# All four quarters of the low halves of the weights on VectorE instead of two on VectorE and two on GpSimd

## The chip, the cores and the metric

The kernel runs on one core of one Trainium2 chip. The metric is the device time of one execution of the whole program, in microseconds. The kernel before was run three times: 3681.49 us in the median, from 3681.25 to 3684.7 us.

## The reference, cut to what matters

The program is one inference step of a decoder layer for 256 prompt tokens and 8 sample tokens (264 columns together): sparse attention and a gated delta network, an output projection, and a mixture of small experts (PEER). The parts that matter here are products of big float32 weights with activations:

```python
mixed = (g_nsa * jnp.einsum('bte,ed->btd', o_nsa, P['w_br_a'])
         + g_dn * jnp.einsum('bte,ed->btd', o_dn, P['w_br_b']))
x = x + gt1 * jnp.einsum('btd,de->bte', mixed, P['w_out'])
...
qh = jnp.einsum('td,hdk->thk', xb, P['w_peer_q'])
...
act = jax.nn.gelu(jnp.einsum('thkd,td->thk', P['w_peer_u'][eidx], xb))
return jnp.einsum('thk,thkd->td', wts * act, P['w_peer_v'][eidx])
```

The kernel does not gather experts by token. It multiplies all 16384 experts with all tokens and weights them by a routing matrix that is zero where an expert was not chosen.

## The kernel before

**Tiles.** A weight tile is 128 partitions x 4096 float32 (2 MB). The tiles come one after the other into a ring of four slots (`ring`). A quarter is 1024 columns of a tile.

**Three passes.** Two stretches of the program make a product in three TensorE passes of a faster type (`three_pass`, L891 to L893): the high half of the weights by the high half of the activations, the low half of the weights by the high half of the activations, and the high half of the weights by the low half of the activations. For this each tile is split. ScalarE copies the four quarters into a high half (`wd_hi` at L1288 for dense tiles, `w_hi` at L1398 for expert tiles; two buffers, called parts 0 and 1). The low half is the tile minus its high half, and is written over the tile in the ring (`w_lo`). Quarters 0 and 1 of every low half are made by VectorE, by `dense_rest` (L1791) and `lo_part` (which calls `lo_chunk`, L1902). Quarters 2 and 3 are made by GpSimd, at L490 for the dense tiles and L483 for the expert tiles. GpSimd does nothing else in these stretches. TensorE waits for both before it begins a tile.

**Dense tiles.** 24 tiles: 8 of `w_br`, 8 of `w_out`, 8 of `w_peer_q`, 96 matmuls each. VectorE works in a written order: it takes the results of tile n out of PSUM, then calls `dense_rest` for tile n+2. Before the first tile it splits the activations (L1784) and then tiles 0 and 1. Before the expert tiles it does the same with `h2_lo` (L1902 too) and the first three expert tiles.

**Expert tiles.** There are 64 groups of 256 experts. For groups 20 to 63 ("pair stretch") TensorE does alternately a values tile of one group (`expert_values`, 96 matmuls with `act_hi` and `act_lo`) and a score tile of a later one (`expert_scores`, 96 matmuls with `h_hi` and `h_lo`). The scores of groups 0 to 19 are computed earlier, beside the routing, so the last 20 tiles are values tiles alone ("values-only stretch"; it begins in effect with the last two values tiles of the pair stretch, which have no score tile between them). A score tile and a values tile each wait for the whole low half of their own tile.

A values tile fills PSUM in eight groups of 12 matmuls, into two pairs of banks in turn. After each group VectorE adds the pair to an accumulator (L1930, "sum m", m from 0 to 7); group m may begin when sum m-2 is done (`acc_added`). The order of VectorE's work in a values tile is written by `expert_sum`, which calls a function `beside(m)` after sum m. In `splitting`, `beside` makes quarters 0 and 1 of the low half of the **next** tile on TensorE after sums 1 and 4. In the pair stretch that next tile is a score tile, and after the eight sums VectorE makes the quarters of the following values tile and then its activations (`late_act`: L1912 multiplies by the routing, L1913 copies the high half, L1914 subtracts). In the values-only stretch the activations are made after sum 2 (`then`). Sum 7 waits until TensorE has ended the values tile (`slot_used`). One sequence of VectorE's instructions, in order, no other engine in between:

```python
for m in range(8):
    if m < 7:
        dve.wait_ge(S["acc_mm"], 7 * g + m + 1)
    else:
        dve.wait_ge(slot_used[s], use + 2)
    ...
    dve.tensor_tensor(dst, dst, psum[:, v:v + 2, 0:NT], ALU.add).then_inc(S["acc_added"], 1)
    beside(m)
```

**Queues.** The ring loads and the routing loads are issued by SyncE (L284, L432, L461), which waits on TensorE's `slot_used`. GpSimd issues no DMA. ScalarE starts the high half of a tile when the part that it overwrites is free, which is when TensorE has ended the tile before the one now running.

Of the kernel before, what the change touches and what calls it, by code (L numbers as in the profile page):

```python
# [22 lines left out]
ALU = mybir.AluOpType  # L23
# [34 lines left out]
SLOTS = 4  # L58
SLOT = KT * 256
# [9 lines left out]
N_DENSE = 24  # L69
# [4 lines left out]
N_EARLY = 20  # L74
N_LATE = N_GROUP - N_EARLY
# [30 lines left out]
def build_program(nc, I, O):  # L106
    with ExitStack() as ctx:
        def sb(name, shape, dt=F32):
            return ctx.enter_context(nc.sbuf_tensor(name, shape, dt))

        def sem(name):
            return ctx.enter_context(nc.semaphore(name))
# [4 lines left out]
        ring = sb("ring", [P, SLOTS, SLOT])  # L117
# [100 lines left out]
        def overlay(name, tensor, column, shape):  # L218

            return nc.alloc_sbuf_tensor_at(name, shape, F32R, offset=nc.lookup_mloc(tensor).addr + 4 * column)  # L220
# [4 lines left out]
        w_hi = overlay("w_hi", arena, 7392, [P, 2, SLOT])  # L225
        h2_hi = overlay("h2_hi", arena, 7392 + 2 * SLOT, [P, KT, NT])
        w_lo = overlay("w_lo", ring, 0, [P, SLOTS, SLOT])
# [9 lines left out]
        def dense_hi(part, c):  # L237

            return quarter_hi[0][:, c, :] if part == 0 else quarter_hi[1 + c // 2][:, c % 2, :]
# [21 lines left out]
            s2_mm s2_ready s2_stored z_silu smp_rows smp_kq smp_mm smp_evac smp_vn smp_diag smp_outer  # L261
            smp_new smp_stored dn_out o_top o_split x_again br_done x1_done keys_in pq_evac key_mm scores_in best_sub best_exp
            chosen chosen_turned chosen_evac onehot route_mm route_free route_evac route_stored
            route_in0 route_in1 split_hi split_lo split_lo2 act_chain gelu_early gelu_stored0 gelu_stored1 expert_gelu expert_act acc_mm acc_added y_ready""".split()
        S = {n: sem(n) for n in names}

        def slot_kt(s):
# [206 lines left out]
        @block.gpsimd  # L474
        def _(pool):
            pool.memset(gateS[:], 0.0).then_inc(S["consts_set"], 1)

            def lo_half(s, part, split):

                for c in (2, 3):  # L480
                    r = slice(c * SLOT // 4, (c + 1) * SLOT // 4)
                    pool.wait_ge(S["split_hi"], 4 * (split + 1 + N_DENSE) + c + 1)
                    pool.tensor_tensor(w_lo[:, s, r], ring[:, s, r], w_hi[:, part, r], ALU.subtract).then_inc(S["split_lo2"], 1)  # L483

            for q in range(N_DENSE):
                s = q % 4
                for c in (2, 3):
                    r = slice(c * SLOT // 4, (c + 1) * SLOT // 4)
                    pool.wait_ge(S["split_hi"], 4 * q + c + 1)
                    pool.tensor_tensor(w_lo[:, s, r], ring[:, s, r], dense_hi(q % 2, c), ALU.subtract).then_inc(S["split_lo2"], 1)  # L490
            lo_half(0, 0, 0)
            lo_half(2, 1, 1)
            with pool.Fori(0, N_LATE // 2 - 1) as i:
                for n, (s, part) in enumerate(((1, 0), (0, 1), (3, 0), (2, 1))):
                    lo_half(s, part, 4 * i + n + 2)
            lo_half(1, 0, 2 * N_LATE - 2)
            lo_half(3, 1, 2 * N_LATE - 1)
            with pool.Fori(0, N_EARLY // 4) as i:
                for s in range(SLOTS):
                    lo_half(s, s % 2, 4 * i + s + 2 * N_LATE)  # L500

        @block.tensor
        def _(pe):
# [70 lines left out]
            for n, (t0, count, _) in enumerate(NORM_GROUPS):  # L574
                head_sum(n, count)
# [89 lines left out]
            for q in range(4):  # L665
# [11 lines left out]
                for j in range(4):  # L677
                    b, g, r = j // G, j % G, slice(32 * j, 32 * j + 32)
# [11 lines left out]
                for a in range(13):  # L690
                    lo = (a * P if a < 4 else 512 if a == 4 else NC0 + 512 + (a - 5) * P)
                    n = NC0 if a == 4 else P
# [3 lines left out]
                for j in range(4):  # L696
                    b, g, r = j // G, j % G, slice(32 * j, 32 * j + 32)
                    for a in range(13):
                        n = NC0 if a == 4 else P
# [37 lines left out]
            for hb in range(2):  # L737
# [6 lines left out]
                for v, tile in ((0, T_DNK), (2, T_DNQ)):  # L744
                    for a in range(8):
                        h, r = 4 * hb + a // 2, slice(a % 2 * P, (a % 2 + 1) * P)
# [24 lines left out]
            for n in range(6):  # L771
# [8 lines left out]
                s, part = 2 + n // 3, n % 3 * 2  # L780
# [108 lines left out]
            def three_pass(out, w, w_top, x, x_top, start, stop):  # L889

                pe.matmul(out, w_top, x_top, start=start, stop=False)  # L891
                pe.matmul(out, w, x_top, start=False, stop=False)  # L892
                return pe.matmul(out, w_top, x, start=False, stop=stop)  # L893
# [4 lines left out]
                return w_lo[:, q % 4, k * 256 + j * P:k * 256 + (j + 1) * P], top  # L898

            def split_done(q):  # L900
                pe.wait_ge(S["split_lo"], 2 * q + 2)
                pe.wait_ge(S["split_lo2"], 2 * q + 2)

            pe.wait_ge(S["o_split"], 4)
            for n in range(8):
# [100 lines left out]

            def expert_scores(b, part, split, g):

                pe.wait_ge(S["split_lo"], 2 * (split + N_DENSE) + 6)
                pe.wait_ge(S["split_lo2"], 2 * (split + N_DENSE) + 2)  # L1010

                pe.wait_ge(S["expert_gelu"], g + 1)
                top, rest = (ap.rearrange("p (k n) -> p k n", k=KT) for ap in (w_hi[:, part], w_lo[:, 2 * b]))
                for j in range(2):
                    for k in range(KT):
                        c = slice(j * P, (j + 1) * P)
                        mm = three_pass(bank[2 * b + j][:, 0:NT], rest[:, k, c], top[:, k, c], h2_lo[:, k, :], h2_hi[:, k, :],
                                        k == 0, k == KT - 1)
                mm.then_inc(slot_used[2 * b], 1)

            def expert_values(b, s, part, split, g):

                pe.wait_ge(S["split_lo"], 2 * (split + N_DENSE) + 6)
                pe.wait_ge(S["split_lo2"], 2 * (split + N_DENSE) + 2)
                pe.wait_ge(S["expert_act"], g + 1)
                for d in range(KT):
                    if d % 2 == 0:

                        pe.wait_ge(S["acc_added"], 8 * g + d // 2 + 1)
                    for j in range(2):  # L1030
                        c = slice(j * D + d * P, j * D + (d + 1) * P)
                        mm = three_pass(bank[4 + d % 4][:, 0:NT], w_lo[:, s, c], w_hi[:, part, c], act_lo[:, b, j, :], act_hi[:, b, j, :],
                                        j == 0, j == 1)
                    if d % 2 == 1:
                        mm.then_inc(slot_used[s] if d == KT - 1 else S["acc_mm"], 1)
# [15 lines left out]
        def _(act):  # L1051
# [55 lines left out]
            for n, (t0, count, _) in enumerate(NORM_GROUPS):  # L1107
                head_square(n, t0, count)
                if n:
                    head_std(n - 1, NORM_GROUPS[n - 1][1], 1.0 / P)  # L1110
# [313 lines left out]
        def _(dve):  # L1424
# [79 lines left out]
            for v, w in enumerate(("wck", "wcv")):  # L1504
# [4 lines left out]
                c = CK[:, v, :, :, 1:1 + N_CMP].rearrange("p b g n -> p (b g) n")  # L1509
# [10 lines left out]
            c = CK[:, 0, :, :, 1:1 + N_CMP].rearrange("p b g n -> p (b g) n")  # L1520
# [66 lines left out]
            for u in range(2 * H):  # L1587
                if u + 1 < 2 * H:
                    unit_max(u + 1)
                h, a, n = u // 2, u % 2, P * (u % 2 + 1)  # L1590
                f, s = sm1[:, u % 2, 1, :], SB[u % 3]
# [56 lines left out]
            for c in range(2):  # L1648
                r = slice(c * P, (c + 1) * P)
                ins = dve.tensor_tensor_scan(rowsG[:, r], ones[0:H, :], rows2[:, 0, r], 0.0, ALU.mult, ALU.add)  # L1650
            ins.then_inc(S["g_rows"], 1)
            for n in range(5, 9):
                t0 = T_DNQ + 4 * (n - 5)
                dve.wait_ge(S["hn_std"], n + 1)
                r = rs[n % 2]
# [98 lines left out]
            for n in range(9):  # L1754
# [6 lines left out]
                if n:  # L1761
                    m = n - 1
# [22 lines left out]

            def dense_rest(q):

                for c in range(2):
                    r = slice(c * SLOT // 4, (c + 1) * SLOT // 4)
                    dve.wait_ge(S["split_hi"], 4 * q + c + 1)  # L1790
                    dve.tensor_tensor(w_lo[:, q % 4, r], ring[:, q % 4, r], dense_hi(q % 2, c), ALU.subtract).then_inc(S["split_lo"], 1)  # L1791
# [107 lines left out]
            def lo_chunk(dst, src, top, count):  # L1899

                dve.wait_ge(S["split_hi"], count)
                dve.tensor_tensor(dst, src, top, ALU.subtract).then_inc(S["split_lo"], 1)  # L1902

            def lo_part(s, part, split, c):
                r = slice(c * SLOT // 4, (c + 1) * SLOT // 4)
                lo_chunk(w_lo[:, s, r], ring[:, s, r], w_hi[:, part, r], 4 * (split + 1 + N_DENSE) + c + 1)
# [9 lines left out]
            def late_act(b, i, g):  # L1916
                dve.wait_ge(S["expert_gelu"], g + 3)
                expert_act(b, i + 1, g)
# [14 lines left out]
            def splitting(s, part, split, then=None):  # L1933

                def beside(m):
                    if m in (1, 4):
                        lo_part(s, part, split, m // 3)
                    if m == 2 and then:
                        then()
                return beside  # L1940
# [1 line left out]
            for k in range(0, KT, 4):  # L1942
                lo_chunk(h2_lo[:, k:k + 4, :], hT[:, k:k + 4, :], h2_hi[:, k:k + 4, :], 4 * N_DENSE + k // 4 + 1)
            for s, part, split in ((0, 0, 0), (2, 1, 1), (1, 0, 2)):
                for c in range(2):
                    lo_part(s, part, split, c)
            late_act(0, 0, 0)
            with dve.Fori(0, N_LATE // 2 - 1) as i:
                for m in range(2):

                    expert_sum(2 * m + 1, i + 39, 2 * i + m, splitting(2 * m, 1, 4 * i + 2 * m + 3))
                    for c in range(2):
                        lo_part(3 - 2 * m, 0, 4 * i + 2 * m + 4, c)
                    late_act(1 - m, i + m, 2 * i + m + 1)
            expert_sum(1, V_USE - 1, N_LATE - 2, splitting(3, 1, 2 * N_LATE - 1, lambda: late_act(1, N_LATE // 2 - 1, N_LATE - 1)))
# [161 lines left out]
```

## Time and profile before

| what | before |
|---|---|
| median of three runs | 3681.49 us |
| profiled execution, span from first to last instruction | 3681.6 us |
| TensorE (matmul) busy | 3085.9 us (84%) |
| VectorE busy | 1966.3 us (53%) |
| ScalarE busy | 864.9 us (23%) |
| GpSimd busy | 741.3 us (20%) |
| mean granted TensorE clock | 0.915 of full speed |

The profile is of one execution; its own time is the span, 3681.6 us, and the runs' median stands 0.1 us below it. A busy share is an average over stages: the dense tiles take about 320 us from 1450 us on, the expert tiles the last 1490 us. What the change is worth is read from those stages and from the waits in them.

### The profile page before, as it was taken

How to read it: one execution, taken by the hardware profiler on the slowest of the kernel's cores; microseconds unless marked ns; L12 is line 12 of the kernel's file. 1: busy time of each engine (PE TensorE's matmuls, PEld its weight loads, DVE VectorE, ACT ScalarE, POOL GpSimd, SP SyncE). 2: the span in 40 equal slices, each digit the busy share in tenths (PEclk: the TensorE clock that was granted, in tenths of full speed). 3: DMA queues.
4: the chain of work that ended last, by engine and by line, in shares of the span. 5: the costliest groups of instructions: out<-in, count | busy, mean ns of one | idle time of the engine just before them, and what ended most of it. 6: DMA issues, size and time to landing. Idle time of an engine off the chain costs nothing.

```text
span 3681.6 us, 52628 instructions
## 1 busy us (share of the span) xinstructions
PE 3085.9 (84%) x20823; PEld 2785.5 (76%) x20823; DVE 1966.3 (53%) x2951; ACT 864.9 (23%) x1156; POOL 741.3 (20%) x269
## 2 busy tenths in 40 slices
PE   5889975845678897998999869999999999997786
PEld 2667754733566686998888759999999999997776
DVE  0344337411623203732598536767666776677776
ACT  1000012411211211333104323333333333332221
POOL 0000000000000002442000014444444444443332
PEclk8999987976786898998999989999999999999998
DMA  9466753133120666543342664444444544434443
GB/s 403 179 248 224 276 198 125 47 124 122 50 95 29 251 253 273 189 178 133 140 163 96 200 174 171 175 185 171 168 171 172 190 171 168 173 144 166 150 147 112
DMA packets 140227, 626.37 MB, mean 170 GB/s; under 512 B 18918, under 2 KB 84838, under 8 KB 106726
## 3 DMA queue, kind: packets, MB, share of 16 engines
q1 hardware_dynamic: 137254, 619.66, 45.3%
q10 hardware_dynamic: 2880, 5.41, 0.4%
q8 instruction: 66, 1.08, 0.1%
q14 instruction: 27, 0.22, 0.0%
HBM read 593.22 MB, written 40.18 MB: 172 GB/s over the span
## 4 chain that ended last, share of the span: by engine, by line
PE 67%; DVE 16%; DMA 7%; issue 6%; SPq 2%; ACT 1%; DVEq 1%; ACTq 0%
PE psum L891 13%; PE psum L893 13%; PE psum L892 13%; PE psum L531 12%; PE psum L973 6%; DMA ring<-in_w_ada 2%; DMA route_w<-arena 2%; DVE w_lo L1902 2%; DVE arena L1930 2%; PE psum L511 2%; DVE arena L1912 1%; DMA ring<-in_w_in 1%; PE psum L997 1%; DVE xT L1466 1%; DVE CK L1467 1%
## 5 line engine op out<-in xcount | busy, mean ns | idle before, releaser
L483 POOL TENSOR_TENSOR w_lo<-ring,w_hi 128x1024 fp32r<-128x1024 f32 x216 | 611.5, 2852 | 1283.4 <-ACT w_hi L1398 1283.4
L891 PE MATMUL psum<-act_hi,w_hi 128*128 128x264 f32 x2048 | 612.5, 299 | 135.2 <-DVE arena L1930 135.2
L531 PE MATMUL psum<-hT,ring 128*128 128x264 f32 x2560 | 599.7, 397 | 71.7 <-DMA ring<-in_w_in 36.0
L531 PEld LDWEIGHTS psum<-hT,ring 128*128 128x128 f32 x2560 | 497.6, 196 | 169.1 <-issue 71.8
L892 PE MATMUL psum<-act_hi,w_lo 128*128 128x264 f32 x2048 | 604.4, 295 | 0.0
L893 PE MATMUL psum<-act_lo,w_hi 128*128 128x264 f32 x2048 | 604.4, 295 | 0.0
L1398 ACT ACTIVATE w_hi<-ring 128x1024 fp32r<-128x1024 f32 x432 | 421.1, 1048 | 661.7 <-PE psum L893 661.7
L1930 DVE TENSOR_TENSOR arena<-arena,psum 128x528 f32<-128x528 f32 x512 | 353.8, 701 | 404.3 <-PE psum L893 403.8
L891 PEld LDWEIGHTS psum<-act_hi,w_hi 128*128 128x128 f32 x2048 | 407.5, 199 | 153.1 <-DVE arena L1930 153.1
L490 POOL TENSOR_TENSOR w_lo<-ring,wd_hi 128x1024 fp32r<-128x1024 f32 x48 | 129.4, 2718 | 1621.5 <-ACT wd_hi L1288 1621.5
L891 PE MATMUL psum<-h_hi,w_hi 128*128 128x264 f32 x1408 | 403.1, 286 | 31.4 <-DVE w_lo L1902 31.4
L892 PEld LDWEIGHTS psum<-act_hi,w_lo 128*128 128x128 f32 x2048 | 408.1, 199 | 0.0
L893 PEld LDWEIGHTS psum<-act_lo,w_hi 128*128 128x128 f32 x2048 | 407.7, 199 | 0.0
L893 PE MATMUL psum<-h_lo,w_hi 128*128 128x264 f32 x1408 | 403.1, 286 | 0.0
L892 PE MATMUL psum<-h_hi,w_lo 128*128 128x264 f32 x1408 | 400.5, 284 | 0.0
L1902 DVE TENSOR_TENSOR w_lo<-ring,w_hi 128x1024 fp32r<-128x1024 f32 x216 | 378.6, 1770 | 28.5 <-ACT w_hi L1398 28.5
L1434 DVE TENSOR_TENSOR adaT<-psum,params 128x18 f32 x48 | 8.5, 177 | 548.3 <-PE psum L520 548.3
L973 PE MATMUL psum<-hT,ring 128*128 128x264 f32 x1280 | 293.6, 389 | 2.7 <-ACT arena L1325 2.0
L891 PEld LDWEIGHTS psum<-h_hi,w_hi 128*128 128x128 f32 x1408 | 266.1, 189 | 31.8 <-issue 31.8
L973 PEld LDWEIGHTS psum<-hT,ring 128*128 128x128 f32 x1280 | 242.4, 192 | 43.2 <-ACT arena L1325 2.2
L892 PEld LDWEIGHTS psum<-h_hi,w_lo 128*128 128x128 f32 x1408 | 266.2, 189 | 0.0
L893 PEld LDWEIGHTS psum<-h_lo,w_hi 128*128 128x128 f32 x1408 | 264.9, 188 | 0.0
(396 smaller groups left out, 3989.7 us busy)
## 6 DMA issues: line engine op xcount, KB each, us to landing
ring<-in_w_peer_u SPq DMA_DIRECT2D x64, 2048.0 KB, 8.2
ring<-in_w_peer_v SPq DMA_DIRECT2D x64, 2048.0 KB, 8.2
ring<-in_w_ada SPq DMA_DIRECT2D x48, 2048.0 KB, 12.7
ring<-in_w_in SPq DMA_DIRECT2D x42, 2048.0 KB, 8.3
arena<-route_w SPq DMA_DIRECT2D x64, 264.0 KB, 8.1
ring<-in_cache_cmp SPq DMA_DIRECT2D x64, 256.0 KB, 3.3
ring<-in_cache_slc SPq DMA_DIRECT2D x64, 256.0 KB, 3.0
ring<-in_w_br SPq DMA_DIRECT2D x8, 2048.0 KB, 12.1
```

Of the source, the lines that this page charges most:

```text
L483: pool.tensor_tensor(w_lo[:, s, r], ring[:, s, r], w_hi[:, part, r], ALU.subtract).then_inc(S["split_lo2"], 1)
L490: pool.tensor_tensor(w_lo[:, s, r], ring[:, s, r], dense_hi(q % 2, c), ALU.subtract).then_inc(S["split_lo2"], 1)
L511: mm = pe.matmul(bank[4 + s % 2][g:g + 32, 0:256], cstat[:, k, :], w[:, k, :], start=(k < 4), stop=(k >= KT - 4), tile_position=(0, g))
L531: mm = pe.matmul(bank[b + j][:, 0:NT], w[:, k, j * P:(j + 1) * P], hT[:, k, :], start=(k == 0), stop=(k == KT - 1))
L891: pe.matmul(out, w_top, x_top, start=start, stop=False)
L892: pe.matmul(out, w, x_top, start=False, stop=False)
L893: return pe.matmul(out, w_top, x, start=False, stop=stop)
L973: mm = pe.matmul(bank[b + j][:, 0:NT], slot_kt(s)[:, k, j * P:(j + 1) * P], hT[:, k, :], start=(k == 0), stop=(k == KT - 1))
L997: mm = pe.matmul(bank[4 + b][:, t * P:(t + 1) * P], O2[:, b, t, :], O1[:, b, t, :], start=True, stop=True)
L1398: act.activation(w_hi[:, part, r], ring[:, s, r], ACT.Copy).then_inc(S["split_hi"], 1)
L1902: dve.tensor_tensor(dst, src, top, ALU.subtract).then_inc(S["split_lo"], 1)
L1930: dve.tensor_tensor(dst, dst, psum[:, v:v + 2, 0:NT], ALU.add).then_inc(S["acc_added"], 1)
```

## The change

The GpSimd program for the low halves is taken out, with its semaphore. VectorE makes all four quarters, in the same order of work, and TensorE waits for four quarters from VectorE. In a values tile the quarters of the next tile are made after sums 1, 3, 5 and 7 instead of after sums 1 and 4.

```diff
-            def lo_half(s, part, split):
-                for c in (2, 3):
-                    r = slice(c * SLOT // 4, (c + 1) * SLOT // 4)
-                    pool.wait_ge(S["split_hi"], 4 * (split + 1 + N_DENSE) + c + 1)
-                    pool.tensor_tensor(w_lo[:, s, r], ring[:, s, r], w_hi[:, part, r], ALU.subtract).then_inc(S["split_lo2"], 1)
-            for q in range(N_DENSE):
-                s = q % 4
-                for c in (2, 3):
...
-                    pool.tensor_tensor(w_lo[:, s, r], ring[:, s, r], dense_hi(q % 2, c), ALU.subtract).then_inc(S["split_lo2"], 1)
-            lo_half(0, 0, 0)
...
             def split_done(q):
-                pe.wait_ge(S["split_lo"], 2 * q + 2)
-                pe.wait_ge(S["split_lo2"], 2 * q + 2)
+                pe.wait_ge(S["split_lo"], 4 * q + 4)
...
             def expert_scores(b, part, split, g):
-                pe.wait_ge(S["split_lo"], 2 * (split + N_DENSE) + 6)
-                pe.wait_ge(S["split_lo2"], 2 * (split + N_DENSE) + 2)
+                pe.wait_ge(S["split_lo"], 4 * (split + N_DENSE) + 8)
...
             def expert_values(b, s, part, split, g):
-                pe.wait_ge(S["split_lo"], 2 * (split + N_DENSE) + 6)
-                pe.wait_ge(S["split_lo2"], 2 * (split + N_DENSE) + 2)
+                pe.wait_ge(S["split_lo"], 4 * (split + N_DENSE) + 8)
...
             def dense_rest(q):
-                for c in range(2):
+                for c in range(4):
...
             def splitting(s, part, split, then=None):
                 def beside(m):
-                    if m in (1, 4):
-                        lo_part(s, part, split, m // 3)
+                    if m % 2:
+                        lo_part(s, part, split, m // 2)
                     if m == 2 and then:
                         then()
...
             for s, part, split in ((0, 0, 0), (2, 1, 1), (1, 0, 2)):
-                for c in range(2):
+                for c in range(4):
                     lo_part(s, part, split, c)
...
                     expert_sum(2 * m + 1, i + 39, 2 * i + m, splitting(2 * m, 1, 4 * i + 2 * m + 3))
-                    for c in range(2):
+                    for c in range(4):
                         lo_part(3 - 2 * m, 0, 4 * i + 2 * m + 4, c)
```

## Rows read from the trace of the kernel before

**Rows 1.** Windows: length, busy PE, PEld, DVE, ACT, POOL; clock, DMA share, GB/s
```profile
2220.11:3296.31 1076.20, 1017.55 (x8066) 1008.71 (x8065) 749.08 (x630) 348.85 (x378) 472.90 (x168) 0.98 0.46 174
3296.31:3655.08 358.77, 282.17 (x2018) 273.17 (x2017) 267.41 (x272) 82.50 (x85) 120.00 (x42) 0.92 0.39 142
1449.52:1545.00 95.48, 95.48 (x768) 95.43 (x768) 73.19 (x51) 27.34 (x28) 42.53 (x15) 0.97 0.41 155
```

**Rows 2.** Instructions by line: ns min/median/max, first and last start, shapes
```profile
L1902 DVE TENSOR_TENSOR w_lo<-ring,w_hi x216: 1212/1224/3452, 2188.2 to 3649.6; 128x1024 fp32r<-128x1024 f32 x108
...
L1912 DVE TENSOR_TENSOR arena<-arena x64: 2251/2900/2910, 2212.4 to 3645.0; 128x528 f32<-128x528 f32 x64
...
L1913 DVE CAST act_hi<-arena x64: 434/2501/2520, 2215.3 to 3647.3; 128x528 fp32r<-128x528 f32 x64
...
L1914 DVE TENSOR_TENSOR act_lo<-arena,act_hi x64: 708/709/711, 2217.9 to 3647.8; 128x528 fp32r<-128x528 f32 x64
...
L1784 DVE TENSOR_TENSOR pr_lo<-arena,o_hi x4: 1250/1254/3404, 1435.8 to 1439.3; 128x1056 fp32r<-128x1056 f32 x4
```

**Rows 3.** Timeline of VectorE and GpSimd in one values tile: start, duration, instruction [idle before]
```profile
2838.35 0.70 DVE L1930 TENSOR_TENSOR arena<-arena,psum 128x528 f32<-128x528 f32 x1 [0.66 <-PE psum L893]
2838.97 3.45 DVE L1902 TENSOR_TENSOR w_lo<-ring,w_hi 128x1024 fp32r<-128x1024 f32 x1
2842.35 1.30 DVE L1930 TENSOR_TENSOR arena<-arena,psum 128x528 f32<-128x528 f32 x2
...
2850.77 0.71 DVE L1930 TENSOR_TENSOR arena<-arena,psum 128x528 f32<-128x528 f32 x1 [0.76 <-PE psum L893]
2851.92 2.36 DVE L1902 TENSOR_TENSOR w_lo<-ring,w_hi 128x1024 fp32r<-128x1024 f32 x2 [0.45 <-ACT w_hi L1398]
...
2838.95 5.71 POOL L483 TENSOR_TENSOR w_lo<-ring,w_hi 128x1024 fp32r<-128x1024 f32 x2 [6.73 <-ACT w_hi L1398]
```

**Rows 4.** Timeline of TensorE, pair stretch: first matmuls of tiles (act_hi values, h_hi scores), one restart
```profile
2784.99 0.28 PE L891 MATMUL psum<-act_hi,w_hi 128*128 128x264 f32 x1
...
2798.84 0.29 PE L891 MATMUL psum<-h_hi,w_hi 128*128 128x264 f32 x1
...
2810.59 0.28 PE L891 MATMUL psum<-act_hi,w_hi 128*128 128x264 f32 x1
...
2823.47 0.29 PE L891 MATMUL psum<-h_hi,w_hi 128*128 128x264 f32 x1
...
2835.22 0.28 PE L891 MATMUL psum<-act_hi,w_hi 128*128 128x264 f32 x1
...
2843.09 0.39 PE L891 MATMUL psum<-act_hi,w_hi 128*128 128x264 f32 x1 [1.84 <-DVE arena L1930]
...
2850.57 0.29 PE L891 MATMUL psum<-h_hi,w_hi 128*128 128x264 f32 x1
```

**Rows 5.** Timeline of TensorE, values-only stretch: the longer restart of two following tiles
```profile
3376.51 0.39 PE L891 MATMUL psum<-act_hi,w_hi 128*128 128x264 f32 x1 [2.28 <-DVE arena L1930]
...
3392.40 0.40 PE L891 MATMUL psum<-act_hi,w_hi 128*128 128x264 f32 x1 [2.28 <-DVE arena L1930]
```

**Rows 6.** Window just after a restart like that of rows 4; columns of rows 1
```profile
2229.20:2232.50 3.30, 3.30 (x17) 3.30 (x16) 1.84 (x2) 0.00 (x0) 0.35 (x1) 0.50 0.00 0
```

**Rows 7.** Timeline of TensorE and VectorE at the start of dense and expert tiles
```profile
1449.52 0.56 PE L891 MATMUL psum<-o_hi,wd_hi 128*128 128x264 f32 x1 [14.19 <-DVE w_lo L1791]
...
1435.78 6.92 DVE L1784 TENSOR_TENSOR pr_lo<-arena,o_hi 128x1056 fp32r<-128x1056 f32 x4
...
2194.91 0.56 PE L891 MATMUL psum<-h_hi,w_hi 128*128 128x264 f32 x1 [31.40 <-DVE w_lo L1902]
...
2181.39 6.85 DVE L1902 TENSOR_TENSOR h_lo<-hT,h_hi 128x1056 fp32r<-128x1056 f32 x4
```

**Rows 8.** Routing and activation loads of SyncE in the values-only stretch
```profile
DMA to landing us min/median/max: 2.6/2.8/3.5
```

**Rows 9.** Page, groups: the expert quarters on VectorE; busy us, mean ns | idle before
```profile
L1902 DVE TENSOR_TENSOR w_lo<-ring,w_hi 128x1024 fp32r<-128x1024 f32 x216 | 378.6, 1770 | 28.5 <-ACT w_hi L1398 28.5
```

More of the change, by code:

```diff
@@ L263, in build_program @@
             chosen chosen_turned chosen_evac onehot route_mm route_free route_evac route_stored
-            route_in0 route_in1 split_hi split_lo split_lo2 act_chain gelu_early gelu_stored0 gelu_stored1 expert_gelu expert_act acc_mm acc_added y_ready""".split()
+            route_in0 route_in1 split_hi split_lo act_chain gelu_early gelu_stored0 gelu_stored1 expert_gelu expert_act acc_mm acc_added y_ready""".split()
         S = {n: sem(n) for n in names}
@@ L476, in _ @@
             pool.memset(gateS[:], 0.0).then_inc(S["consts_set"], 1)
-            def lo_half(s, part, split):
-                for c in (2, 3):
-                    r = slice(c * SLOT // 4, (c + 1) * SLOT // 4)
-                    pool.wait_ge(S["split_hi"], 4 * (split + 1 + N_DENSE) + c + 1)
-                    pool.tensor_tensor(w_lo[:, s, r], ring[:, s, r], w_hi[:, part, r], ALU.subtract).then_inc(S["split_lo2"], 1)
-            for q in range(N_DENSE):
-                s = q % 4
-                for c in (2, 3):
-                    r = slice(c * SLOT // 4, (c + 1) * SLOT // 4)
-                    pool.wait_ge(S["split_hi"], 4 * q + c + 1)
-                    pool.tensor_tensor(w_lo[:, s, r], ring[:, s, r], dense_hi(q % 2, c), ALU.subtract).then_inc(S["split_lo2"], 1)
-            lo_half(0, 0, 0)
[L492 to L500, printed above, removed]
         @block.tensor
```

## The prediction, made before the changed kernel was run

> **What bounds the kernel now.** I read the page for the engines' totals, then the windows by stage, then the waits of TensorE in each stage, and last the timelines of VectorE, GpSimd and TensorE around those waits. In the dense tiles TensorE has no gap: 95.48 us busy in 95.48 us for eight tiles [rows 1]. In the two expert stretches it has: 1017.55 of 1076.20 us and 282.17 of 358.77 us [rows 1]. So the change is worth what it does to the gaps of the expert tiles, and to the two places where TensorE waits for a first low half [rows 7].
>
> The gaps come from VectorE. Alone, a quarter of a low half takes 1.22 us on it; at worst 3.45 us [rows 2]. The long ones stand beside a GpSimd quarter: in rows 3 the quarter of VectorE and the one of GpSimd begin together at 2838.95, and the sum that follows on VectorE begins only at 2842.35. Instructions with two operands in SBUF, or a copy there, are drawn out so (L1912 in the median to 2.90 us, where L1914 with the same shape takes 0.71; L1913 to 2.50 from 0.43 [rows 2]); the sums, which read PSUM, are not, at 0.70 us [rows 3]. A late sum 2 then holds TensorE for 1.84 us [rows 4].
>
> What a gap costs is read from tile starts [rows 4]. A tile without a gap takes 11.75 us (2823.47 to 2835.22), so a matmul starts every 0.122 us and a group of 12 takes 1.47. A values tile with the long gap takes 13.85 us (2784.99 to 2798.84), 2.10 more; one with the short gap of the other values tile 12.88 (2810.59 to 2823.47), 1.13 more; and some with the long gap take 15.35 (2835.22 to 2850.57). The last 1.50 us are the clock: after such a restart TensorE ran 3.30 us at 0.50, its 1.2 GHz level [rows 6]. How often? The 42 pairs of tiles took 1076.20 us [rows 1]; 42 x 23.50 for the tiles and 21 x (2.10 + 1.13) for the gaps leave 21.4 us, which is 14 times 1.50. So the clock fell after 14 of 21 long gaps, two in three, if none fell after a short one. In the values-only stretch, 21 tiles took 358.77 us, 17.08 each [rows 1]; the shorter kind takes 15.89 [rows 5], so the clock fell in about 0.8 of them.
>
> **The change, part by part.** *Prices.* A quarter alone takes 1.22 us; two in a row take 2.36, so the next starts 1.14 after the one before [rows 2, 3]. Two sums take 1.30, so a sum occupies 0.62 [rows 3]. Activations alone: 0.71 + 0.43 + 0.71 with their links, 1.84 until the next instruction. L1912 never ran alone (its minimum is 2.25), so its price is that of L1914, same shape; the other end is 2.25 [rows 2], kept for the range. GpSimd's quarters go, as many as VectorE's, and nothing else stands in its queue. SyncE's and ScalarE's work is not touched; they follow the tile ends.
>
> *Dense tiles: nothing, but a sooner start.* VectorE makes four quarters of 1.22 us per tile, 4.9 in all, for a tile that TensorE begins only after another whole tile of 11.75 us; and it has room, being busy 73.19 of 95.48 us even with the drawn-out rows [rows 1]. That running tile covers it; were the cover gone, the price would be two quarters, 2.4 us, x 24. Before the first tile the four L1784 take 6.92 us from 1435.78 [rows 7]; alone they take 1.25 each [rows 2], so the low half begins at 1440.46, lasts 3 x 1.14 + 1.22, and TensorE starts at 1445.15 rather than 1449.52: -4.4 us. Likewise before the expert tiles, from 2181.39: 2190.76 rather than 2194.91, -4.1 us. Together **-8.5 us**.
>
> *Pair stretch.* In a values tile VectorE now has, per two groups (2.94 us), two sums and a quarter: 2 x 0.62 + 1.14 = 2.38. It keeps up, so both old gaps go. But the last quarter is ordered behind sum 7, and sum 7 waits for the end of the very tile; the score tile waits for that quarter. A new gap stands at each values-to-scores step: the last matmul starts 0.12 before 2850.57 and sum 7 at 2850.77, 0.32 later [rows 3, 4]; the quarter begins 0.62 later and takes 1.22; TensorE follows 0.04 to 0.05 after (first sum of the pair at 2842.35 ends at 2843.05, restart 2843.09). That is 2.21 us from last matmul to first, 2.09 more than now, and 0.11 for the slow first matmul after a wait (0.39 against 0.28): **2.20 us**, at all 42 steps, where now 21 cost 2.10 and 21 cost 1.13. After the tile, VectorE makes four quarters and the activations of the next values tile, 6.4 us from 13.8 us on; that is needed 11.75 us after the score tile began and is covered.
>
> A pair then takes 23.50 + 2.20 = 25.70 us plus the clock. The gap is like the old long one, slightly longer, and that was followed by the low clock two times in three, which bounds the share from below; from above it is every time. I take the middle, 5/6: 26.95 us. Now a pair takes 1076.20 / 42 = 25.62. **+1.33 x 42 = +56 us.**
>
> *Values-only stretch.* From the first matmul at 0, sum 0 begins at 1.67 and each group is ready 1.47 later. Sum 1 at 3.14, quarter 0 at 3.76, sum 2 at 4.90, activations 5.52 to 7.36, sum 3, quarter 1 at 7.98, sum 4 at 9.12. Group 5 should begin at 7.34 but waits for sum 3's end, 8.06: 0.8 us; group 6 waits 0.2 us for sum 4. Sum 5 at 9.89, quarter 2, sum 6 at 11.65, sum 7 at 13.1, quarter 3 at 13.72, ended 14.94; the next tile starts at 15.0, with the slow first matmul 15.1. With L1912 at 2.25 it is about 1.5 more. The clock falls as now, 0.8 x 1.50, so 16.3 against 17.08: **-0.8 x 21 = -17 us**. The routing and activation loads start with the tile and land 2.8 us later [rows 8]; the activations begin at 5.5. That cover is thinner than now, but holds.
>
> Sum: -8.5 + 56 - 17 = **+30.5 us**, on the profiled execution's 3681.6, 0.1 above the runs' median: **3712 us**.
>
> **A rule against this sum.** The trace has the low clock after gaps of about 2 us, two times in three [rows 1, 4, 6]. The Trainium skill, TensorE: Matmul & The Clock Gate, in the section "HAM oscillation — how this bites in real kernels", has a rule by which only idle gaps longer than any of these cost the clock. By that rule the sum would be the one of the first rival, 3635 us. The trace does not agree with it.
>
> **The rivals.** *The clock holds through the new gap* (faster). Say the gap now falls between tiles and the clock does not fall there, nor in the values-only stretch. Then a pair costs 25.70, +0.08 x 42 = +3 us; a values-only tile 15.1, -1.98 x 21 = -42; with -8.5, 3635 us. In general each share s of gaps with a low clock adds 94.5 x s us (63 gaps x 1.50): the sum is -47 + 94.5 s, and it changes sign at s = 0.50. For: 0.95 us gaps show none. Against: 14 of 21 at 2.10, and 0.8 in the values-only tiles. Chance 0.08 for s under 0.42, the bound of faster by 0.2%.
>
> *About half of the gaps lose the clock* (no change). With s from 0.42 to 0.57 the time is 3674 to 3689 us. For: where a gap falls against the clock's steps differs from tile to tile, and two in three is one pattern over 21. Chance 0.14.
>
> *Every gap loses the clock.* s = 1: 3729 us. This lies in the forecast's own range: the forecast with s from 0.58 to 1 has chance 0.73.
>
> *VectorE is not freed* (slower still). If the long rows had another cause than GpSimd's quarter beside them, a quarter would stay at its present mean of 1.77 us [rows 9]. Then the last quarter adds 0.55 at each of 63 steps, 35 us, and a values-only tile with its four quarters 1.7 more, 35 us: about 3780. Against: rows 3, and 0.71 for L1914, which runs once GpSimd is done. Chance 0.05.
>
> That the change doesn't do what it says is excluded by the count: TensorE waits for 4 x (split + 24) + 8 increments, which is the last quarter of its own tile.
>
> **How the numbers follow.** About 0.2% (7.4 us) is what a measurement of this kernel can tell from no change. Forecast 0.73 and VectorE not freed 0.05 make slower 0.78; half 0.14 is same; the clock holding 0.08 is faster. The range reaches from 3686, in the half case, to 3733, every gap low plus 4 us for prices (a quarter at 1.25 over 63 steps is 2 us).
>
> **What would show it.** Right: all quarters, at L1902 and L1791, near 1.22 us, L1912 at 0.71; TensorE's waits at L891 released by L1902 rather than L1930, some 42 of 2 us at score tiles and 21 more; no wait inside a pair's values tile; starts at about 1445 and then 4 us sooner again. Pair period 25.7 or 27.2, values-only 15.1 or 16.6. The mean clock of the pair stretch below today's 0.98. Wrong: a pair period near 25.7 throughout (the clock held), quarters still over 2 us, or activations that wait for a DMA in the values-only stretch.

## The result, and the profile after

The changed kernel took **3714.68 us** in the median of four runs (3711.25 to 3721.02); the kernel before took 3682.60 us beside it (four runs, 3681.25 to 3684.70). The ratio is 1.0086, with a 95% interval of 1.0068 to 1.0104: slower, by 32 us. The forecast was 3712, from 3686 to 3733. The profile after is of the longest of the four runs, 3721.02 us with a span of 3719.2, so its parts add up to 37.6 us more than the span before.

First the prices. The instructions by line of the kernel after (ns min/median/max, first and last start in us, shapes); L1875 is the quarter of an expert tile, L1764 that of a dense tile, L1885 to L1887 are the activations:

```profile
L1875 DVE TENSOR_TENSOR w_lo<-ring,w_hi x432: 1217/1219/1227, 2188.9 to 3689.7; 128x1024 fp32r<-128x1024 f32 x144
...
L1764 DVE TENSOR_TENSOR w_lo<-ring,wd_hi x96: 1216/1219/1229, 1444.8 to 1747.5; 128x1024 fp32r<-128x1024 f32 x96
...
L1885 DVE TENSOR_TENSOR arena<-arena x64: 700/702/705, 2213.5 to 3681.5; 128x528 f32<-128x528 f32 x64
...
L1886 DVE CAST act_hi<-arena x64: 434/435/437, 2214.2 to 3682.3; 128x528 fp32r<-128x528 f32 x64
```

Every long row of [rows 2] is gone: with GpSimd silent, no quarter takes over 1.23 us (3.45 before), and the multiplication takes 0.70 us, where its median was 2.90. VectorE makes twice as many quarters in less time: it is busy 1877.4 us against 1966.3. And yet the kernel is slower. The windows of the same two stretches as [rows 1], the pair stretch and the values-only stretch (length, busy PE, PEld, DVE, ACT, POOL; clock, DMA share, GB/s):

```profile
2218.85:3347.67 1128.82, 1044.48 (x8067) 1035.88 (x8065) 680.93 (x798) 348.68 (x378) 0.00 (x0) 0.95 0.44 166
3347.67:3691.15 343.48, 286.70 (x2018) 273.47 (x2017) 243.34 (x315) 82.38 (x85) 0.00 (x0) 0.92 0.41 148
```

The pair stretch is 52.6 us longer (1076.20 before), its clock down from 0.98 to 0.95; the values-only stretch is 15.3 us shorter (358.77 before). Of the longer pair stretch, 26.9 us are TensorE's busy time, though it does the same matmuls: it did more of them at the lower clock (18 more times 1.50 us would be 27). The other 25.7 us are idle time. TensorE's waits in the pair stretch (41 of its 42 steps), and then in the values-only stretch (us in total, times, longest):

```profile
PE psum L867 <- DVE w_lo L1875: 82.3, 41, 2.0
```

```profile
PE psum L867 <- DVE w_lo L1875: 42.1, 20, 2.2
PE psum L867 <- DVE arena L1903: 12.1, 21, 0.6
```

The releaser has changed. Before, it was a sum; now it is a quarter, once per pair, and always for 2.01 us. VectorE's timeline over the end of one values tile (start, duration, instruction, idle before) shows which quarter:

```profile
2254.13 1.22 DVE L1875 TENSOR_TENSOR w_lo<-ring,w_hi 128x1024 fp32r<-128x1024 f32 x1
2255.27 0.70 DVE L1903 TENSOR_TENSOR arena<-arena,psum 128x528 f32<-128x528 f32 x1
2256.44 0.70 DVE L1903 TENSOR_TENSOR arena<-arena,psum 128x528 f32<-128x528 f32 x1 [0.47 <-PE psum L869]
2257.06 5.76 DVE L1875 TENSOR_TENSOR w_lo<-ring,w_hi 128x1024 fp32r<-128x1024 f32 x5
```

The row of 2256.44 is sum 7, which had to wait for the tile's end. Behind it, at 2257.06, five quarters stand in a row: the last one for the score tile that TensorE is waiting for, then four for the next values tile. TensorE's rows at two such steps, each with the first matmul of the tile behind the score tile (`act_hi`), and two windows just behind the steps:

```profile
2230.46 0.28 PE L869 MATMUL psum<-act_lo,w_hi 128*128 128x264 f32 x1
2232.74 0.39 PE L867 MATMUL psum<-h_hi,w_hi 128*128 128x264 f32 x1 [2.01 <-DVE w_lo L1875]
...
2244.56 0.28 PE L867 MATMUL psum<-act_hi,w_hi 128*128 128x264 f32 x1
...
2258.41 0.39 PE L867 MATMUL psum<-h_hi,w_hi 128*128 128x264 f32 x1 [2.01 <-DVE w_lo L1875]
...
2271.74 0.28 PE L867 MATMUL psum<-act_hi,w_hi 128*128 128x264 f32 x1
```

```profile
2232.74:2236.00 3.26, 3.25 (x26) 3.26 (x27) 3.26 (x4) 2.00 (x3) 0.00 (x0) 1.00 0.94 382
2258.41:2261.70 3.29, 3.29 (x16) 3.29 (x17) 3.29 (x4) 1.93 (x3) 0.00 (x0) 0.56 0.95 393
```

At 2258.41 the quarter had begun 1.35 us before: 1.22 us of work and 0.13 until TensorE starts. After the first gap the clock held; after the second it stood at the 1.2 GHz level for most of the window, and 16 matmuls began instead of 26. Both had the same idle time. The first score tile lasted 11.82 us (to 2244.56), the second 13.33 (to 2271.74). All score tiles last either 11.8 to 11.9 us or 13.3 to 13.4, and 32 of 42 are of the long kind.

In the values-only stretch a tile has two restarts. TensorE's timeline there:

```profile
3362.64 0.39 PE L867 MATMUL psum<-act_hi,w_hi 128*128 128x264 f32 x1 [1.93 <-DVE w_lo L1875]
...
3387.58 0.39 PE L867 MATMUL psum<-act_hi,w_hi 128*128 128x264 f32 x1 [0.60 <-DVE arena L1903]
...
3394.64 0.38 PE L867 MATMUL psum<-act_hi,w_hi 128*128 128x264 f32 x1 [2.11 <-DVE w_lo L1875]
...
3404.35 0.39 PE L867 MATMUL psum<-act_hi,w_hi 128*128 128x264 f32 x1 [0.62 <-DVE arena L1903]
...
3411.40 0.38 PE L867 MATMUL psum<-act_hi,w_hi 128*128 128x264 f32 x1 [2.11 <-DVE w_lo L1875]
```

The short one (0.6 us) is the wait for sum 3, which stands behind the activations; the long one is again the quarter behind sum 7. From one long restart to the next is 16.76 us here, and 15.2 where the clock held (4 of 20). The long idle times are 2.10 to 2.17 us, but for the first one, of 1.93.

Last, the two first tiles, VectorE and TensorE:

```profile
1440.15 4.76 DVE L1757 TENSOR_TENSOR pr_lo<-arena,o_hi 128x1056 fp32r<-128x1056 f32 x4
...
1449.60 0.56 PE L867 MATMUL psum<-o_hi,wd_hi 128*128 128x264 f32 x1 [9.90 <-DVE w_lo L1764]
...
2184.33 4.69 DVE L1875 TENSOR_TENSOR h_lo<-hT,h_hi 128x1056 fp32r<-128x1056 f32 x4
...
2193.67 0.56 PE L867 MATMUL psum<-h_hi,w_hi 128*128 128x264 f32 x1 [27.08 <-issue]
```

From the split to the first matmul it is 9.45 us instead of 13.74, and 9.34 instead of 13.52 [rows 7]: -4.3 and -4.2 us.

### The profile page after: what moved, and what is told of

Its sections match the earlier page's. It is cut to its first block, busy times and chain, and to the rows that moved or that the text cites. A ratio compares the mean times of both kernels' runs of the same rounds, so it can differ in the third digit from the quotient of the medians.

```text
span 3719.2 us, 52449 instructions
## 1 busy us (share of the span) xinstructions
PE 3124.2 (84%) x20823; PEld 2817.0 (76%) x20823; DVE 1877.4 (50%) x3215; ACT 863.6 (23%) x1156; POOL 0.3 (0%) x5
## 4 chain that ended last, share of the span: by engine, by line
PE 71%; DVE 14%; DMA 6%; issue 4%; SPq 2%; ACT 1%; DVEq 1%; ACTq 0%
PE psum L867 15%; PE psum L869 14%; PE psum L868 14%; PE psum L507 12%; PE psum L948 6%; DVE w_lo L1875 3%; DMA ring<-in_w_ada 2%; PE psum L487 2%; DMA route_w<-arena 1%; DMA ring<-in_w_in 1%; DVE arena L1903 1%; PE psum L972 1%; DVE xT L1439 1%; DVE CK L1440 1%; PE psum L682 1%
## 5 line engine op out<-in xcount | busy, mean ns | idle before, releaser
L867 PE MATMUL psum<-act_hi,w_hi 128*128 128x264 f32 x2048 | 600.6, 293 | 56.8 <-DVE w_lo L1875 44.2
L867 PE MATMUL psum<-h_hi,w_hi 128*128 128x264 f32 x1408 | 430.0, 305 | 111.4 <-DVE w_lo L1875 84.3
L1875 DVE TENSOR_TENSOR w_lo<-ring,w_hi 128x1024 fp32r<-128x1024 f32 x432 | 511.7, 1219 | 10.8 <-ACT w_hi L1371 10.8
L869 PE MATMUL psum<-h_lo,w_hi 128*128 128x264 f32 x1408 | 425.1, 302 | 0.0
L868 PE MATMUL psum<-h_hi,w_lo 128*128 128x264 f32 x1408 | 423.6, 301 | 0.0
L867 PEld LDWEIGHTS psum<-h_hi,w_hi 128*128 128x128 f32 x1408 | 289.4, 206 | 120.4 <-issue 120.4
L868 PEld LDWEIGHTS psum<-h_hi,w_lo 128*128 128x128 f32 x1408 | 289.7, 206 | 0.0
L869 PEld LDWEIGHTS psum<-h_lo,w_hi 128*128 128x128 f32 x1408 | 289.0, 205 | 0.0
L487 PE MATMUL psum<-ring,cstat 128*32 128x256 f32 x1536 | 109.4, 433 | 42.9 <-DMA ring<-in_w_ada 41.5
L1362 ACT ACTIVATE arena<-psum 128x528 f32<-128x528 f32 x44 | 26.9, 612 | 495.2 <-PE psum L869 495.2
```

The costliest lines, as they stand in the source:

```text
L487: mm = pe.matmul(bank[4 + s % 2][g:g + 32, 0:256], cstat[:, k, :], w[:, k, :], start=(k < 4), stop=(k >= KT - 4), tile_position=(0, g))
```

## The experiments

Each ratio compares with the kernel before on the same chip. The first four shared one chip (before: 3687.58 us, 13 runs), the last two another (before: 3683.94 us, 7 runs). The changed kernel was not measured again beside them, so a distance to its 3714.68 us can be some 5 us off, which is how far the medians of the kernel before lie apart. Except for the first, all are edits of the changed kernel.

**The dense half alone.** Is the dense part worth something or nothing? The kernel before, in which only the 24 dense tiles get all four quarters from VectorE. The loop taken out is GpSimd's, the last one is that of `dense_rest` on VectorE:

```diff
-            for q in range(N_DENSE):
-                s = q % 4
-                for c in (2, 3):
...
-                    pool.tensor_tensor(w_lo[:, s, r], ring[:, s, r], dense_hi(q % 2, c), ALU.subtract).then_inc(S["split_lo2"], 1)
...
-                pe.wait_ge(S["split_lo"], 2 * q + 2)
-                pe.wait_ge(S["split_lo2"], 2 * q + 2)
+                pe.wait_ge(S["split_lo"], 4 * q + 4)
...
-                for c in range(2):
+                for c in range(4):
```

> The dense half of the change alone: VectorE makes all quarters of the 24 dense tiles, GpSimd still makes quarters 2 and 3 of the expert tiles. My theory: the dense tiles gain only the sooner start of the first one, 4.3 us (four activation quarters and four weight quarters without a GpSimd quarter beside them), and the expert stretches stay as before: pair period 25.6 us, values-only 17.1. About 3678 us, no change that can be told. Rival: the dense tiles become a bound of VectorE, with gaps in TensorE between 1449 and 1766 us: each of 24 tiles up to 2.4 us longer, up to 3740 us.

Measured: 3681.73 us (ten runs), ratio 0.999 (0.998 to 1.000). The page's group of the expert quarters is that of [rows 9] again:

```profile
L1895 DVE TENSOR_TENSOR w_lo<-ring,w_hi 128x1024 fp32r<-128x1024 f32 x216 | 378.6, 1771 | 28.8 <-ACT w_hi L1391 28.8
```

So the dense half gains 6 us by the medians and at most some 7 by the interval, and the whole loss is made in the expert tiles.

**The last quarter after sum 6.** If the gap comes from the place of one instruction, moving it in front of the wait for the tile's end removes gap and clock loss at once. One line:

```diff
-                    if m % 2:
+                    if m in (1, 3, 5, 6):
                         lo_part(s, part, split, m // 2)
```

> The changed kernel with one thing moved: the last quarter is made after sum 6 instead of after sum 7, so it is no longer ordered behind the end of the tile. My theory (the slowdown is that order): the gap at a values-to-scores step falls from 2.2 us to about 0.7, so short that the clock does not fall after it: pair period 24.3 to 24.5 us against 26.88; values-only about 13.6 against 16.36. 42 x 2.5 + 21 x 2.7 = 162 us less than the changed kernel: about 3555 us, faster than both. Rival (VectorE simply has too much work in a values tile since GpSimd is gone): the quarters are the same work, so the wait goes elsewhere and the time stays within 10 us of 3715.

Measured: 3558.16 us, ratio 0.9643 (0.9627 to 0.9659). VectorE and TensorE at the first step of this kernel, then a window within the pair stretch:

```profile
2226.93 1.22 DVE L1875 TENSOR_TENSOR w_lo<-ring,w_hi 128x1024 fp32r<-128x1024 f32 x1
2228.07 0.69 DVE L1903 TENSOR_TENSOR arena<-arena,psum 128x528 f32<-128x528 f32 x1
2228.28 0.39 PE L867 MATMUL psum<-h_hi,w_hi 128*128 128x264 f32 x1 [0.82 <-DVE w_lo L1875]
```

```profile
2300.00:3200.00 900.00, 869.32 (x7038) 861.74 (x7037) 589.72 (x695) 305.23 (x331) 0.00 (x0) 1.00 0.48 182
```

The quarter now begins at 2226.93, while the tile still runs, and TensorE starts 0.13 us after its end; sum 7 comes behind it and no one waits for that. The idle time is 0.82 us, the clock 1.00. A pair takes 24.55 us (42 from 2215.56 to 3246.54) against 26.88, a values-only tile 13.77 against 16.36: 98 + 54 us of the 156.5 us between the two medians (161.5 if each is taken against the kernel before on its own chip). One line turns a loss of 32 us into a gain of 129.

**Quarters after sums 1, 2, 4 and 5.** The same, so early that the rest of the gap goes too:

```diff
-                    if m % 2:
-                        lo_part(s, part, split, m // 2)
+                    if m in (1, 2, 4, 5):
+                        lo_part(s, part, split, (1, 2, 4, 5).index(m))
```

> The changed kernel with the quarters made after sums 1, 2, 4 and 5. My theory: in the pair stretch every quarter is done before the tile ends, so the gap at the step goes altogether (pair period 23.5 to 23.7 us), with at most 0.2 us of waits for sums inside the tile; in the values-only stretch the second quarter and the activations stand together after sum 2, which costs there: period about 13.8. About 3525 us. Rival (too much work for VectorE): the sums fall behind in the tile, and TensorE waits at L867 for sums, 1 to 2 us a tile: 3650 us or more.

Measured: 3526.10 us, ratio 0.9559 (0.9543 to 0.9575). The same window, and TensorE's waits over both stretches:

```profile
2300.00:3200.00 900.00, 900.00 (x7309) 895.69 (x7308) 617.11 (x723) 316.98 (x345) 0.00 (x0) 1.00 0.50 187
```

```profile
PE psum L867 <- DVE arena L1903: 36.5, 21, 1.7
```

In the pair stretch TensorE is never idle: 23.65 us a pair, near the 23.50 of two tiles without a gap. What is left is one wait of 1.7 us per values-only tile, where sums stand behind quarter 1 and the activations.

**Matmuls that fill the gap.** Part of the loss should be the clock and not the waiting itself. Here the gap stays, but TensorE works through it: 15 matmuls without a use, into PSUM banks that the score tile then overwrites, between the end of a values tile and the wait for the last quarter.

```diff
-            def expert_scores(b, part, split, g):
-                pe.wait_ge(S["split_lo"], 4 * (split + N_DENSE) + 8)
+            def expert_scores(b, part, split, g, filler=0):
                 pe.wait_ge(S["expert_gelu"], g + 1)
+                for n in range(filler):
+                    pe.matmul(bank[2 * b][:, 0:NT], h2_hi[:, n, 0:P], h2_hi[:, n, :], start=True, stop=True)
+                pe.wait_ge(S["split_lo"], 4 * (split + N_DENSE) + 8)
...
-                    expert_scores(m, 1, 4 * i + 2 * m + 3, 2 * i + m + 2)
+                    expert_scores(m, 1, 4 * i + 2 * m + 3, 2 * i + m + 2, 15)
```

> The changed kernel with the gap left in place but filled: before each score tile of the pair stretch TensorE does 15 matmuls (1.83 us) into the bank pair that the score tile then overwrites. The wait for the last quarter stays as long as it was. My theory (the clock falls because TensorE stood still): the gap costs 2.2 us as before, but the clock no longer falls in the pair stretch: period 25.6 to 25.8 us against 26.88, about 50 us less than the changed kernel, 3665 us. Rival (the slow 3.3 us come from something else, the restart itself or the order of matmuls): period unchanged near 26.9, 3715 us.

Measured: 3664.06 us, ratio 0.9933 (0.9914 to 0.9952), and 50.6 us less than the changed kernel (55.6 if each is taken against the kernel before on its own chip), with 630 matmuls more. The fillers by line, the window of the pair stretch, and one of the values-only stretch, which has none:

```profile
L986 PE MATMUL psum<-h_hi x630: 280/284/287, 2226.4 to 3279.8; 128*128 128x264 f32 x158
```

```profile
2226.40:3280.00 1053.60, 1048.82 (x8504) 1040.03 (x8502) 666.51 (x781) 342.18 (x371) 0.00 (x0) 1.00 0.46 172
3300.00:3600.00 300.00, 251.09 (x1764) 239.30 (x1764) 212.90 (x277) 70.22 (x73) 0.00 (x0) 0.92 0.43 159
```

The clock is 1.00 where the fillers are and 0.92 where they are not. A pair takes 25.65 us (41 from the first filler of the first pair to that of the last), the 25.70 that the prediction had for a pair without clock loss. So the wait itself still costs 2.15 us a pair (25.65 - 23.50), and the low clock behind it cost 42 x (26.88 - 25.65) = 52 us.

**Everything spread.** In the values-only stretch, from which the wait of the third experiment comes, the quarters go after sums 0, 1, 4 and 5, the routing multiplication after sum 2, and the rest of the activations after sum 3:

```diff
+                    order = (0, 1, 4, 5) if then else (1, 2, 4, 5)
+                    if m in order[:quarters]:
+                        lo_part(s, part, split, order.index(m))
                     if m == 2 and then:
                         then()
+                    if m == 3 and rest:
+                        rest()
```

> Quarters after sums 1, 2, 4 and 5 in the pair stretch as in the run before; in the values-only stretch quarters after sums 0, 1, 4 and 5, the multiplication by the routing after sum 2, and the other two activation instructions after sum 3. My theory (in the values-only stretch what is left is only that too much stands between two sums at one place): VectorE's work is 8 x 0.62 + 4 x 1.14 + 1.84 = 11.4 us in an 11.75 us tile; spread like this each wait of TensorE shrinks to some tenths: period 12.7 against 13.85, 23 us less: about 3503 us. Rival (VectorE is the bound of that stretch whatever the order, or the activations now wait for their loads): period stays at 13.5 or more, 3520 to 3530 us.

Measured: 3499.72 us, ratio 0.9506 (0.9489 to 0.9523): the fastest of all, 184 us under the median of the kernel before. A window within its values-only stretch:

```profile
3240.00:3460.00 220.00, 219.16 (x1658) 205.75 (x1658) 195.91 (x259) 69.44 (x72) 0.00 (x0) 1.00 0.57 207
```

TensorE is busy for 219.16 of 220 us, at full clock. A tile takes 12.73 us, 0.98 more than one without a gap: the first matmul of a group still comes late, by too little to show as idle time. In the tile from 3265.65 to 3278.46 that is so in four of the eight groups, where it starts 0.25 to 0.31 us after the matmul before it (0.12 is usual).

**One quarter back to GpSimd.** VectorE is now busy for 196 of those 220 us. Would help from GpSimd pay here? The kernel above, with the last quarter of each of the 20 values-only tiles made by GpSimd:

```diff
+            with pool.Fori(0, N_EARLY // 4) as i:
+                for s in range(SLOTS):
+                    r = slice(3 * SLOT // 4, SLOT)
...
+                    pool.tensor_tensor(w_lo[:, s, r], ring[:, s, r], w_hi[:, s % 2, r], ALU.subtract).then_inc(S["split_lo2"], 1)
```

> The run with the spread order, but in the values-only stretch alone GpSimd makes the last quarter of each tile again, so VectorE has 1.14 us less to do in a tile in which it is nearly full. My theory (a GpSimd quarter keeps VectorE's two-operand SBUF instructions waiting while it runs): GpSimd's quarter starts about 4.3 us into the tile and runs 2.4 to 2.9 us; the activations that stand there wait up to 2 us, which is more than the 1.14 us saved: period about 13.7 against 12.7, 20 us more than the spread order, about 3523 us. Rival (help from GpSimd pays where VectorE is the bound): period 11.8 to 12.2, 10 to 20 us less than the spread order, about 3485 us.

Measured: 3528.20 us, ratio 0.9578 (0.9562 to 0.9594): 28.5 us slower than without the help. A tile takes 14.1 us against 12.73. GpSimd's row and VectorE's rows of one tile, then TensorE's waits in that stretch from 3230 us on, and the one wait ahead of them:

```profile
3307.30 3.42 POOL L481 TENSOR_TENSOR w_lo<-ring,w_hi 128x1024 fp32r<-128x1024 f32 x1 [10.65 <-ACT w_hi L1380]
...
3307.24 1.22 DVE L1884 TENSOR_TENSOR w_lo<-ring,w_hi 128x1024 fp32r<-128x1024 f32 x1
3308.38 0.70 DVE L1917 TENSOR_TENSOR arena<-arena,psum 128x528 f32<-128x528 f32 x1
3308.99 2.29 DVE L1894 TENSOR_TENSOR arena<-arena 128x528 f32<-128x528 f32 x1
3311.41 0.70 DVE L1917 TENSOR_TENSOR arena<-arena,psum 128x528 f32<-128x528 f32 x1
```

```profile
PE psum L872 <- DVE arena L1917: 24.3, 19, 1.3
```

```profile
3226.33 0.39 PE L872 MATMUL psum<-act_hi,w_hi 128*128 128x264 f32 x1 [2.03 <-DVE arena L1917]
```

GpSimd's quarter stretches VectorE's multiplication from 0.70 to 2.29 us, and it ends 0.56 us after GpSimd's row (3311.28 against 3310.72, with rough POOL ends). VectorE loses 1.59 us to save 1.22, and loses it ahead of a sum for which TensorE waits. The sum in between, which reads PSUM, keeps its 0.70 us. So does VectorE's own quarter its 1.22 us, which by these rows began 0.06 us before GpSimd's: of VectorE's instructions with both operands in SBUF, it was the one begun while GpSimd's was running that was drawn out.

## Why the prediction was right

**Prices.** A quarter at 1.22 us and L1912 at the price of L1914 (0.71 us): measured 1.219 and 0.702. The choice between 0.71 and 2.25 was the right one, and the rival in which VectorE is not freed (3780 us) falls by these rows. The last experiment shows the cause from the other side, since one GpSimd quarter brings the long row back.

**Starts.** -4.4 and -4.1 us predicted, -4.3 and -4.2 measured; nothing else in the dense tiles, as the first experiment has it too. The row that the prediction read covers the first eight dense tiles; over all 24 TensorE does have waits (19.1, 3.4 and 1.3 us, for activations that VectorE makes), but they are the same in both kernels.

**The new gap.** 2.20 us predicted at 42 steps. In the profile a values tile up to the score tile takes 13.84 to 13.91 us, 2.1 to 2.2 over the 11.75 of a tile without a gap, a pair whose score tile kept the clock 25.7, and no wait is left within the values tile. That it comes from the place behind sum 7 is shown by the second experiment, which changes that place alone.

**The clock.** The low clock was to follow 5/6 of the gaps, a pair to take 26.95 us, +56 us in all. It followed 32 of 42, 0.76; a pair took 26.88, +52.6 us. The share was a guess between bounds of two thirds and one, and a little high. The rival in which about half of the gaps lose the clock falls by these 32 of 42. The rival in which the clock holds has its condition made true by the fourth experiment, at 25.65 us a pair, so the term is shown and not only argued: without it in the pair stretch alone, the kernel was 23.5 us faster than before instead of 32 slower. Both the second and the fourth kernel take it away, one by a shorter gap, one by work in it.

The Trainium skill (TensorE: Matmul & The Clock Gate, section "HAM oscillation — how this bites in real kernels") has a rule by which gaps as short as these would leave the clock alone. The trace after disagrees with it: 48 of 62 gaps of 1.9 to 2.2 us were followed by the low clock.

**The values-only stretch.** 16.3 us a tile and -17 us predicted; 16.36 and -15.3 measured. The low clock came in 16 of 20 intervals, the 0.8 of the prediction; without it a tile took 15.24 instead of 15.1.

**What was not in the sum.** The terms measured in the profile are -4.3 - 4.2 + 52.6 - 15.3 = +28.8 us, against +30.5 predicted. The profiled execution is 37.6 us longer than that of before; the other 8.8 us lie in stages that the change doesn't touch (4.4 in the first 1435 us, 2.9 between the dense and the expert start, 1.5 at the end). Two of the four runs of the kernel are 9 to 10 us shorter than the profiled one, so this is taken for scatter between executions; which of its stages scatter wasn't measured. The mechanism came out as forecast and each term near it; that the median then lies within 3 us of 3712 is in part luck, since the share of the low clock was a guess and stages outside the sum moved by more than that.

## What to carry to other kernels

On an engine that works in order, an instruction written behind a wait for a consumer's end can't be hidden under that consumer: before moving work between engines, ask what its last instruction stands behind, since moving one instruction forward by one sum was worth some 156 us here. Price a short idle time of TensorE with the clock that may follow it: two microseconds of waiting cost up to 1.5 more here. And help from a second engine can cost the helped one more than it takes over: one multiplication went from 0.70 to 2.29 us beside a quarter of 1.22. The Trainium skill (Perfetto Trace Analysis, section "Optimizing Scalar/DVE Operations") warns that moving work between VectorE and GpSimd might not help, as they share a read port to SBUF. The last experiment agrees that it did not help, at 28.5 us for 20 quarters; it does not show the port itself.

## What the runs showed of the hardware that was not expected

Gaps of one and the same length don't always have the same price, and slightly shorter ones were much cheaper. Low clock after a restart, as the tile times show it (1.5 us more or not):

| kernel, stretch | idle before the restart | followed by the low clock |
|---|---|---|
| after, values-only | 1.93 us once, else 2.10 to 2.17 | 16 of 20 (not after the 1.93) |
| after, pair | 2.01 us | 32 of 42 |
| before, pair [rows 4] | 1.84 us | 14 of 21 (worked out in the prediction) |
| sums 1, 2, 4, 5, values-only | 1.73 to 1.75 us | 2 of 21 |
| one quarter on GpSimd, values-only | 2.03 us once, else 1.2 to 1.3 | 0 of 20 |
| last quarter after sum 6, both | 0.5 to 0.8 us | none, clock 1.00 |

These stretches differ in more than the gap: in how long TensorE worked without one, and in a second, shorter gap per tile in the values-only stretch after the change. What decides was not tried; the shares are those of these kernels and no rule.
